# Two-layer encoder trunk: six of the eight column blocks of each MLP's up projection as three pairs of seven block products

## The chip, the cores and the metric

The kernel runs on one core of a Trainium2 chip. The metric is device time in microseconds of one execution, the median of the runs shown. All times below are microseconds unless they are marked ns.

## The reference

A trunk of two layers over 512 tokens of width 1024. Each layer has a token mixer (the first a Mamba-2 scan, the second windowed attention), a cross-attention into 256 memory tokens, and then an MLP. The change touches only the MLP:

```python
D_MODEL, SEQ, D_FF = 1024, 512, 4096

def squared_relu_mlp(u, w_up, w_down):
    return jnp.square(jax.nn.relu(u @ w_up)) @ w_down

# in each of the two layers, h is (1, 512, 1024):
u = rmsnorm(h, norm_mlp_pre[i])
h = h + rmsnorm(squared_relu_mlp(u, w_up[i], w_down[i]), norm_mlp_post[i])
```

So the up projection is 512 x 1024 times 1024 x 4096, and the down projection 512 x 4096 times 4096 x 1024, in float32, twice.

## The kernel before

**Products in three matmuls.** Each float32 operand is split into a high part in the rounded type fp32r and a low part, the rest. A product is three matmuls, high by high, low by high and high by low, into the same PSUM bank. ScalarE makes the high part of a weight panel (`hi`, L708, and `right_hi`, L1118, in the down projection), VectorE the low part as raw minus high (`lo`, L1296, and `right_lo`, L1764).

**Panels and rings.** Weights come in panels of 128 partitions x 2 x 512 numbers, half a megabyte, that SyncE loads into a ring `raw`. The parts go to rings `whi` and `wlo` of four panels. TensorE counts finished panels in `panel_done`; the high part of panel n waits until panel n-4 is done, and both part-making engines run LOOK = 3 panels ahead. A load waits for the low part that frees its slot (`lo_done`). Every engine works through its own list strictly in the order written.

**The up projection before.** The input u lies as `uhi` and `ulo`, 1024 features on partitions by 512 tokens. The 4096 output columns are eight blocks of 512. A block takes four panels; for each panel, four groups of 128 columns (one PSUM bank each, G0 to G3) take two slices of 128 features times three matmuls with 512 tokens as the moving operand, 24 matmuls a panel, 96 a block (L1990). The first block is different: function `split` runs it in two halves of 256 tokens (L2071, 96 matmuls each), so that it can begin while the last tokens of u are still being normalised. Blocks 1 to 7 are a hardware loop on each engine. After a block, VectorE writes relu of a bank into `og` and ScalarE squares it into `hid` (L1745, L1106).

**The down projection** (`product`, `block_product`, L2417 to L2421) is already done as seven block products, M5, M2, M3, M1, M4, M7, M6 in this order, of 8 panels each; a panel is 12 matmuls of 512. Four of them use sums of quarters of the weights, which GpSimd lets the DMA engines build in DRAM (`tsum`, `weight_sum`), one step at each entry of `W0_SUM_AT` and `W1_SUM_AT`, numbers of finished panels. `left_parts` and `left_sums` make parts and sums of hid for it. Its first parts, `early`, lie outside the space of u.

**Around it.** Before an MLP, `boundary` finishes the output projection: norms, h, the transposed u (`turn_u` on TensorE into pairs of banks `U_BANK`, `u_hi` on ScalarE L1040, `u_lo` on VectorE), between the panels of the projection behind it. The gains of the norms (`g_post`, `g_pre`) are rows of 1024 that SyncE broadcasts to all partitions (`gains`, L494 and L496); for the MLP's own post norm that is done ahead of block 4.

Of the kernel before, what the change touches and what calls it, by code (L numbers as in the profile page):

```python
# [58 lines left out]
UP, PROD, DOWN = 8, 7, 14  # L59
B_KV, N_KV = 39, 23  # L60
B_QA, N_QA = 40, 24
B_QB, N_QB = 41, 25
B_Q1, N_Q1 = 42, 26
B_W1, N_W1 = 43, 27
B_F1, N_F1 = 46, 29
# [52 lines left out]
F_W0, F_F0, F_KV, F_QA, F_QB, F_Q1, F_W1, F_F1 = 13, 14, 22, 23, 24, 25, 26, 27  # L118
# [15 lines left out]
SUMS_AT = {(M5, 1): (1, 3), (M2, 3): (2, 0), (M2, 5): (2, 1), (M2, 7): (2, 2), (M3, 1): (2, 3),  # L134
# [6 lines left out]
W0_SUM_AT = tuple(range(54, 64, 2)) + tuple(range(72, 100, 2)) + (104, 108)  # L141
W1_SUM_AT = tuple(range(162, 176, 2)) + tuple(range(190, 216, 2)) + (222, 228, 234, 240)
# [24 lines left out]
def build(nc, a, out):  # L167
    ctx = ExitStack()
    with ctx:
# [10 lines left out]
        def put(name, shape, dt=F32, off=None):  # L180
# [4 lines left out]
            if off is None:  # L185
# [96 lines left out]
                 for c, ats in enumerate(((0, 4), (16, 88)))]  # L282
# [31 lines left out]

        def chunk_of(where, c):

            return hid[:, where[0], where[1], 4 * c:4 * c + 4, :]
# [25 lines left out]
        P_DOWN = (4 * (B_F0 + UP), 4 * (B_F1 + UP))  # L343
        BANKS = {M5: (G[0], G[1]), M2: (G[2], G[3]), M3: (G[0], G[1]), M1: (X[0], X[1]), M4: (G[2], G[3]),
# [53 lines left out]
        down_in = [sem(f"down_in{i}") for i in range(4)]  # L398
# [29 lines left out]
        def _(sp):  # L428
# [92 lines left out]
            def mlp(i, blk):  # L521
                up = view(a["w_up"][i], 0, 8)
                for f in range(2):
                    if f == 1:
                        sp.wait_ge(h_done, 8 * i + 4)
                        sp.wait_ge(u_tok_done, 8 * i + 4)
                        if i == 0:
                            gains("norm_mlp_post", "norm_mix_pre", 0, 1)
                        else:
                            gains("norm_mlp_post", None, 1, None)  # L530
                    with sp.Fori(0, 4) as j:
                        for q in range(4):
                            load(up[q, 4 * f + j], blk + 4 * f + j, q)
                for r in range(PROD):
                    if r in WEIGHT_SUM:
                        for x in range(4):
                            sp.wait_ge(sum_in[x], 16 * WEIGHT_SUM[r][1][i])
                    for q in range(8):
                        n = 8 * r + q
                        sp.wait_ge(lo_done, P_DOWN[i] + n - (1 if n < 2 else 3))  # L540
                        sp.dma_start(down_raw[n % 4][:, :, :], right(i, r, q)).then_inc(down_in[n % 4], 16)
# [3 lines left out]
            for q in range(4):  # L545
                sp.wait_ge(lo_done, 4 * B_KV + q - 3)
                sp.dma_start(down_raw[q][:, :, :], v[q, 0]).then_inc(down_in[q], 16)
# [133 lines left out]
        def _(act):  # L681
# [4 lines left out]
            def hi(blk, q, skip=None):  # L686
# [4 lines left out]
                if isinstance(blk, int) and blk == B_KV:  # L691
                    act.wait_ge(down_in[q], 16 * DOWN + 16)
                    src = down_raw[q]
                else:
                    if skip is None:
                        skip = DOWN + 1 if blk > B_KV else 0
# [13 lines left out]
            def ahead(blk, qs=range(4), skip=None):  # L710
                for q in qs:
                    hi(blk + (q + LOOK) // 4, (q + LOOK) % 4, skip)
# [330 lines left out]

            def boundary(m, nb):
# [11 lines left out]
                if m % 2 == 0:  # L1056
                    norm_out(m, 3)
# [6 lines left out]
                if m % 2 == 0:  # L1064
                    hi(nb, 3)
                u_hi(m, 2)
                u_hi(m, 3)

# [17 lines left out]
            def mlp(i, f0, blk):  # L1086
# [3 lines left out]
                def half_hid(x, b):  # L1090

                    act.activation(hid[:, x, 0, b, :], og[b % 2][:, 0:256], ACT.Square).then_inc(hidsq_done, 1)
# [8 lines left out]

                def squares(f, j):

                    for b in range(4):
                        act.wait_ge(bank_free[b], f0 + 4 * f + j + 1)
                        act.activation(hid[:, :, f, 4 * j + b, :], og[b % 2][:, :].rearrange("p (s n) -> p s n", s=2),  # L1106
                                       ACT.Square).then_inc(hidsq_done, 1)

                for f in range(2):
                    with act.Fori(1 - f, 4 - f) as j:  # L1110
                        ahead(blk + 4 * f + j, skip=(DOWN + 1) * i)
                        squares(f, j)

                def right_hi(n):

                    act.wait_ge(down_in[n % 4], 16 * ((DOWN + 1) * i + n // 4) + 16)
                    act.wait_ge(panel_done, P_DOWN[i] + n - 3)
                    act.activation(whi[n % 4][:, :, :], down_raw[n % 4][:, :, :], ACT.Copy).then_inc(hi_done, 1)  # L1118

                def left_parts(r, c):  # L1120

                    if r in SUM_OF:
                        act.wait_ge(left_sum, 16 * i + 4 * SUM_RANK[SUM_OF[r]] + c + 1)
                    else:
                        act.wait_ge(hidsq_done, 36 * i + (20 if r < M3 else 36))
                    if (r, c) not in ((M5, 0), (M5, 1)) and r < M6:
                        act.wait_ge(panel_done, P_DOWN[i] + max(8 * r + 2 * c - 6, 0))
                    act.activation(left(r, c)[0], chunk_of(LEFT[r], c), ACT.Copy).then_inc(left_hi_done, 1)

# [1471 lines left out]
```

## Time and profile before

| | |
|---|---|
| median of 3 runs | 1295.66 (1294.74 to 1295.89) |
| the profiled execution | 1294.74, its span 1293.0 |
| TensorE matmuls busy | 1281.8 |
| TensorE weight loads busy | 1058.1 |
| VectorE busy | 811.8 |
| ScalarE busy | 656.3 |
| GpSimd busy | 161.5 |
| mean granted TensorE clock | 0.999 |

The span is from the first to the last instruction; the time of the execution holds some 1.7 more around it. Matmuls overlap in the record (a wide one is 0.39 long, and the next begins 0.23 later), so the pace is read from stretches with a count, not from the duration of one.

### The profile page before, as it was taken

The numbers are of one execution on the slowest core, as the hardware profiler recorded it, in microseconds if no ns is written. First come the engines' busy times: TensorE is split into PE (matmuls) and PEld (weight loads), VectorE is DVE, ScalarE is ACT, GpSimd is POOL, SyncE is SP. The second block draws the span as 40 slices with busy tenths as digits, with TensorE's granted clock in tenths as the row PEclk, the third lists the DMA queues.
The fourth block names the chain that finished last, engine by engine and source line by source line (L and its number), as shares of the span: only waits on it lengthen the run. The fifth ranks groups of instructions, "written<-read, shape, count | busy, mean of one in ns | idle before, by whom it ended". The sixth has DMA issues, their size and how long they took to land.

```text
span 1293.0 us, 17991 instructions
## 1 busy us (share of the span) xinstructions
PE 1281.8 (99%) x6743; PEld 1058.1 (82%) x6743; DVE 811.8 (63%) x1160; ACT 656.3 (51%) x1141; POOL 161.5 (12%) x195
## 2 busy tenths in 40 slices
PE   9999999999999999999999999999999999999998
PEld 7777878888778988888888898777788888888886
DVE  5676686888544633346787974776374334478887
ACT  6645455677533423235555744775453323365663
POOL 0056353452000000000000000000000000000000
PEclk9999999999999999999999999999999999999999
DMA  7588775354864468858866527646224678669854
GB/s 247 159 269 267 219 180 152 103 165 131 219 155 99 147 198 202 217 170 217 252 207 192 183 83 174 129 108 158 66 82 122 219 182 208 227 189 246 249 173 153
DMA packets 110367, 230.01 MB, mean 178 GB/s; under 512 B 8134, under 2 KB 18646, under 8 KB 110038
## 3 DMA queue, kind: packets, MB, share of 16 engines
q1 hardware_dynamic: 84240, 159.93, 38.0%
q0 software_dynamic: 21760, 67.11, 24.0%
q10 hardware_dynamic: 4294, 2.00, 0.9%
q8 instruction: 45, 0.74, 0.2%
q14 instruction: 28, 0.23, 0.1%
HBM read 225.69 MB, written 70.04 MB: 229 GB/s over the span
## 4 chain that ended last, share of the span: by engine, by line
PE 93%; DVE 3%; DMA 1%; ACT 1%; issue 1%; DVEq 0%; ACTq 0%
PE G L1990 49%; PE G L2417 4%; PE G L2421 4%; PE G L2419 4%; PE X L2013 3%; PE X L2417 3%; PE X L2419 3%; PE X L2421 3%; PE G L2071 3%; PE X L2071 3%; PE X L1990 3%; PE X L2177 1%; PE X L2186 1%; PE X L2260 1%; DVE conv L1433 1%
## 5 line engine op out<-in xcount | busy, mean ns | idle before, releaser
L1296 DVE TENSOR_TENSOR wlo<-raw,whi 128x1024 fp32r<-128x1024 f32 x143 | 176.9, 1237 | 284.3 <-ACT whi L708 284.1
L1990 PE MATMUL G<-uhi,whi 128*128 128x512 f32 x736 | 294.3, 400 | 1.1 <-DVE sz L1421 0.9
L1990 PE MATMUL G<-uhi,wlo 128*128 128x512 f32 x736 | 287.1, 390 | 0.0
L1990 PE MATMUL G<-ulo,whi 128*128 128x512 f32 x736 | 286.7, 390 | 0.0
L708 ACT ACTIVATE whi<-raw 128x1024 fp32r<-128x1024 f32 x143 | 151.6, 1060 | 244.4 <-PE G L1990 159.3
L1118 ACT ACTIVATE whi<-raw 128x1024 fp32r<-128x1024 f32 x112 | 118.5, 1059 | 122.7 <-PE G L2421 52.0
L1764 DVE TENSOR_TENSOR wlo<-raw,whi 128x1024 fp32r<-128x1024 f32 x112 | 135.7, 1223 | 66.0 <-ACT whi L1118 65.6
L1990 PEld LDWEIGHTS G<-uhi,whi 128*128 128x128 f32 x736 | 138.2, 188 | 32.1 <-issue 2.0
L1990 PEld LDWEIGHTS G<-uhi,wlo 128*128 128x128 f32 x736 | 138.1, 188 | 29.6 <-DVE wlo L1344 0.2
L1990 PEld LDWEIGHTS G<-ulo,whi 128*128 128x128 f32 x736 | 138.3, 188 | 28.5
L608 POOL DMA_DIRECT2D tsum<-in_w_down x32 | 32.9, 1038 | 650.2 <-PE G L1990 536.6
L2417 PE MATMUL G<-whi,left_hi 128*128 128x512 f32 x224 | 87.1, 389 | 0.0
L2419 PE MATMUL G<-whi,left_lo 128*128 128x512 f32 x224 | 87.1, 389 | 0.0
L2421 PE MATMUL G<-wlo,left_hi 128*128 128x512 f32 x224 | 87.1, 389 | 0.0
L651 POOL TENSOR_SCALAR csrow<-csrow,small 128x128 f32<-128x128 f32 x96 | 83.6, 1005 | 8.1 <-DMA csrow<-cs_rows 7.9
L1106 ACT ACTIVATE hid<-og 128x512 f32 (+1 forms) x56 | 34.7, 632 | 47.8 <-DVE og L1745 47.8
L1771 DVE TENSOR_TENSOR left_lo<-hid,left_hi 128x1024 fp32r<-128x1024 f32 x44 | 53.7, 1219 | 0.0
L2417 PE MATMUL X<-whi,left_hi 128*128 128x512 f32 x128 | 49.8, 389 | 0.0
L2419 PE MATMUL X<-whi,left_lo 128*128 128x512 f32 x128 | 49.8, 389 | 0.0
L2421 PE MATMUL X<-wlo,left_hi 128*128 128x512 f32 x128 | 49.8, 389 | 0.0
L2421 PEld LDWEIGHTS G<-wlo,left_hi 128*128 128x128 f32 x224 | 42.0, 188 | 8.8
L2419 PEld LDWEIGHTS G<-whi,left_lo 128*128 128x128 f32 x224 | 42.0, 188 | 8.7
(371 smaller groups left out, 2471.5 us busy)
## 6 DMA issues: line engine op xcount, KB each, us to landing
tsum<-in_w_down POOLq DMA_DIRECT2D x48, 1024.0 KB, 10.4
raw<-in_w_up SPq DMA_DIRECT2D x64, 512.0 KB, 3.9
raw<-tsum SPq DMA_DIRECT2D x64, 512.0 KB, 4.0
raw<-in_w_down SPq DMA_DIRECT2D x48, 512.0 KB, 4.8
raw<-in_ssd_w_in SPq DMA_DIRECT2D x20, 512.0 KB, 4.3
raw<-in_w_mem_kv SPq DMA_DIRECT2D x16, 512.0 KB, 3.7
raw<-in_ssd_w_out SPq DMA_DIRECT2D x16, 512.0 KB, 4.2
raw<-in_swa_w_in SPq DMA_DIRECT2D x16, 512.0 KB, 4.5
```

The source lines that it names most:

```text
L651: seg = ps.tensor_scalar(csrow[v % 3][:, h, :], csrow[v % 3][:, h, :], small[:, R_SUM, x:x + 1], 0.0, ALU.subtract, ALU.min)
L708: act.activation(whi[q][:, :, :], src[:, :, :], ACT.Copy).then_inc(hi_done, 1)
L1118: act.activation(whi[n % 4][:, :, :], down_raw[n % 4][:, :, :], ACT.Copy).then_inc(hi_done, 1)
L1296: dve.tensor_tensor(wlo[q][:, :, :], src[:, :, :], whi[q][:, :, :].bitcast(F32), ALU.subtract).then_inc(lo_done, 1)
L1764: dve.tensor_tensor(wlo[n % 4][:, :, :], down_raw[n % 4][:, :, :], whi[n % 4][:, :, :].bitcast(F32), ALU.subtract).then_inc(lo_done, 1)
L1771: dve.tensor_tensor(lo_at, chunk_of(LEFT[r], c), hi_at.bitcast(F32), ALU.subtract).then_inc(left_lo_done, 1)
L1990: mm = pe.matmul(o, st, mv, start=(kt == 0 and fresh and not go_on), stop=(q == total - 1 and k == 1), skip_group_check=True)
L2013: mm = pe.matmul(o, st, mv, start=False, stop=(x == 3 and k == 1), skip_group_check=True)
L2071: mm = pe.matmul(o, st, mv, start=(q == 0 and k == 0 and fresh), stop=(q == 3 and k == 1), skip_group_check=True)
L2417: pe.matmul(o, hi_at[:, kt, rows], whi[s][:, k, :], start=(fresh and q == 0 and k == 0), stop=False, skip_group_check=True)
L2419: pe.matmul(o, lo_at[:, kt, rows], whi[s][:, k, :], start=False, stop=False, skip_group_check=True)
L2421: mm = pe.matmul(o, hi_at[:, kt, rows], wlo[s][:, k, :], start=False, stop=(q == 7 and k == 1), skip_group_check=True)
```

## The change

Column blocks 0 and 1 stay as they are, but the two halves of block 0 swap banks. Blocks 2 to 7 become three pairs. For a pair, u is cut in 2 x 2 quarters (256 tokens by 512 features), the weights in 2 x 2 (512 features by 512 columns), and the four output quarters come from seven products P1, P5, P6, P2, P7, P3, P4 of 256 tokens by 512 features by 512 columns:

- Four of them take a sum of input quarters (S1 to S4), built once per MLP. For this ScalarE copies u out of PSUM as well, unsplit (`u_copy` to `u_raw`), VectorE adds (`s_add`), and both make parts (`s_hi`, `s_lo`).
- Four take a difference of weight quarters, which VectorE makes in place in the raw panels (`up_add`). The ring of raw panels grows to eight.
- A product has 2 panels of 24 matmuls, with 256 tokens moving. P1 goes to banks X0, X1; ScalarE copies it to G2, G3, and P6 accumulates on the copy; P2 accumulates on P1 itself. P5 goes to X2, X3 and is copied to SBUF (`p5_kept`); VectorE writes P1+P6 plus P5 back to X2, X3, where P3 accumulates; P7 accumulates in G2, G3, then VectorE forms an output with P5, and P4 accumulates on the same banks.
- relu is on ScalarE for the pairs, from PSUM into `hid`, and the square in place; for blocks 0 and 1 VectorE writes relu straight into `hid`. `og` is no longer used there.
- The three pairs are written out, not looped, on all engines. A pair has 14 panels but 15 numbers of the ring (the last one of a pair counts twice in all but the last pair). So UP is 13 instead of 8, and the tables of panel numbers move.
- SyncE: the loads of a pair's panels are issued as the panels of the pair before come free; `gains` moves from ahead of block 4 to ahead of the ninth load (n == 8) of the down projection, behind a wait for the fourth panel of M5.
- GpSimd's weight sums are every fourth panel instead of every second in the pairs.

```diff
-UP, PROD, DOWN = 8, 7, 14
+PROD, UP, DOWN = 7, 13, 14
+PAIRS, STEPS = 3, 14
-W0_SUM_AT = tuple(range(54, 64, 2)) + tuple(range(72, 100, 2)) + (104, 108)
-W1_SUM_AT = tuple(range(162, 176, 2)) + tuple(range(190, 216, 2)) + (222, 228, 234, 240)
+W0_SUM_AT = tuple(range(54, 64, 2)) + (72, 74) + tuple(range(77, 121, 4)) + (121, 124, 128)
+W1_SUM_AT = tuple(range(182, 196, 2)) + (208, 210) + tuple(range(213, 257, 4)) + (262, 268, 274, 280)
...
# SyncE
-                for f in range(2):
-                    if f == 1:
-                        sp.wait_ge(h_done, 8 * i + 4)
-                        sp.wait_ge(u_tok_done, 8 * i + 4)
-                        if i == 0:
-                            gains("norm_mlp_post", "norm_mix_pre", 0, 1)
-                        else:
-                            gains("norm_mlp_post", None, 1, None)
-                    with sp.Fori(0, 4) as j:
-                        for q in range(4):
-                            load(up[q, 4 * f + j], blk + 4 * f + j, q)
+                for j in range(2):
+                    for q in range(4):
+                        load(up[q, j], blk + j, q)
...
+                for g in range(PAIRS):
+                    first = 4 * blk + up_panel(g - 1, 0)
+                    if g == 0:
+                        sp.wait_ge(panel_done, 4 * blk)
+                    for q in range(2):
+                        if g > 0:
+                            sp.wait_ge(up_sum, 24 * i + 8 * (g - 1) + SUM_IN[P4] + q + 1)
+                        block_panel("11", g, q)
+                    for role, r in (("12", P7), ("22", P3), ("21", P4)):
+                        for q in range(2):
+                            if g > 0:
+                                sp.wait_ge(lo_done, first + 2 * r + q + 1)
+                            elif q == 0 and role != "21":
+                                sp.wait_ge(lo_done, 4 * blk + (7 if role == "12" else 8))
+                            block_panel(role, g, q)
...
+                        if n == 8:
+                            sp.wait_ge(panel_done, P_DOWN[i] + 4)
+                            sp.wait_ge(h_done, 8 * i + 4)
+                            sp.wait_ge(u_tok_done, 8 * i + 4)
+                            if i == 0:
+                                gains("norm_mlp_post", "norm_mix_pre", 0, 1)
+                            else:
+                                gains("norm_mlp_post", None, 1, None)
+                        sp.dma_start(down_raw[n % 4][:, :, :], right(i, r, q)).then_inc(ring_in[n % 4], 16)
# ScalarE
+                    if k == 2 * P5:
+                        up_after(g, 2 * P1 + 1)
...
+                        for t in range(2):
+                            copied = act.activation(B_BANKS[t][:, :], A_BANKS[t][:, :], ACT.Copy)
+                        copied.then_inc(p_copied, 1)
+                    ng, nk = up_next(g, k, LOOK)
+                    if ng < PAIRS:
+                        up_hi(ng, nk)
+                    else:
+                        right_hi(nk)
+                    if k == 0 and g > 0:
+                        c21_out(g - 1)
+                        square_out(g - 1, C12)
+                    elif k == 1 and g > 0:
+                        square_out(g - 1, C21)
+                    elif k == 2 * P6:
+                        up_after(g, 2 * P5 + 1)
...
+                            copied = act.activation(p5_kept[:, t, :], C_BANKS[t][:, :], ACT.Copy)
# VectorE
+                    if k == 2 * P2:
+                        up_after(g, 2 * P6 + 1)
+                        dve.wait_ge(p_copied, 2 * (PAIRS * i + g) + 2)
+                        for t in range(2):
+                            added = dve.tensor_tensor(C_BANKS[t][:, :], B_BANKS[t][:, :], p5_kept[:, t, :], ALU.add)
+                        added.then_inc(c_made, 1)
...
+                    if k in (0, 1):
+                        up_add(g, P6, k)
+                    elif k in (3, 4):
+                        up_add(g, P7, k - 3)
+                    elif k in (5, 7):
+                        up_add(g, P4, (k - 5) // 2)
+                    elif k >= 12 and g + 1 < PAIRS:
+                        up_add(g + 1, P5, k - 12)
+                    ng, nk = up_next(g, k, LOOK)
+                    if ng < PAIRS:
+                        up_lo(ng, nk)
# TensorE
-                with pe.Fori(1, UP) as j:
-                    gemm(N_F[i] + j, blk + j, 4, weights_still(u_of), u_wait(U0[2 * i + 2]), bank(f0 + j))
+                gemm(N_F[i] + 1, blk + 1, 4, weights_still(u_of), u_wait(U0[2 * i + 2]), second_free)
+                def up_product(g, r):
+                    hi_u, lo_u = up_left(r)
+                    for q in range(2):
+                        n = 4 * blk + up_panel(g, 2 * r + q)
+                        s = n % 4
+                        pe.wait_ge(lo_done, n + up_fill(g, 2 * r + q))
+                        for y in range(4):
+                            o = UP_BANKS[r][y // 2][:, 256 * (y % 2):256 * (y % 2) + 256]
+                            cols = slice(P * y, P * y + P)
+                            for k in range(2):
+                                kt, fresh = 2 * q + k, r in (P1, P5) and (q, y % 2, k) == (0, 0, 0)
+                                pe.matmul(o, whi[s][:, k, cols], hi_u[:, kt, :], start=fresh, stop=False,
+                                          skip_group_check=True)
+                                pe.matmul(o, whi[s][:, k, cols], lo_u[:, kt, :], start=False, stop=False,
+                                          skip_group_check=True)
+                                mm = pe.matmul(o, wlo[s][:, k, cols], hi_u[:, kt, :], start=False,
+                                               stop=(q == 1 and k == 1), skip_group_check=True)
+                        mm.then_inc(panel_done, up_fill(g, 2 * r + q))
```

## Rows read from the trace of the kernel before

**Rows 1.** The page's first part: busy us, share and instructions by engine.
```profile
PE 1281.8 (99%) x6743; PEld 1058.1 (82%) x6743; DVE 811.8 (63%) x1160; ACT 656.3 (51%) x1141; POOL 161.5 (12%) x195
```

**Rows 2.** The page's chain that ended last, shares by engine.
```profile
PE 93%; DVE 3%; DMA 1%; ACT 1%; issue 1%; DVEq 0%; ACTq 0%
```

**Rows 3.** The same chain in order of time, first MLP: start, us, what, count.
```profile
435.41 11.52 PE X L2071 x96
446.93 152.35 PE G L1990 x672
```

**Rows 4.** Windows of the first MLP: split block, its second half, block 1, the rest.
```profile
422.00:447.00 25.00, 25.00 (x228) 24.52 (x227) 16.37 (x24) 12.63 (x22) 0.00 (x0) 1.00 0.37 119
435.40:446.90 11.50, 11.50 (x98) 11.50 (x97) 4.62 (x6) 4.66 (x7) 0.00 (x0) 1.00 0.28 90
447.00:469.00 22.00, 22.00 (x98) 18.21 (x97) 8.38 (x12) 7.48 (x11) 1.05 (x2) 1.00 0.66 215
469.00:599.00 130.00, 130.00 (x575) 107.66 (x574) 49.78 (x53) 40.69 (x49) 9.14 (x12) 1.00 0.77 206
```
Columns: stretch, us, then busy us and count of TensorE matmuls, TensorE weight loads, VectorE, ScalarE and GpSimd, the granted clock, the DMA engines' share and GB/s.

**Rows 5.** The page's groups for the two weight parts: busy, mean ns | idle before.
```profile
L1296 DVE TENSOR_TENSOR wlo<-raw,whi 128x1024 fp32r<-128x1024 f32 x143 | 176.9, 1237 | 284.3 <-ACT whi L708 284.1
...
L708 ACT ACTIVATE whi<-raw 128x1024 fp32r<-128x1024 f32 x143 | 151.6, 1060 | 244.4 <-PE G L1990 159.3
```

**Rows 6.** Timeline of VectorE, operations back to back: start, duration.
```profile
646.71 1.29 DVE L1802 TENSOR_TENSOR w_sum<-G,w_sum 128x512 f32<-128x512 f32 x2
647.91 1.22 DVE L1758 TENSOR_TENSOR hid<-hid 128x1024 f32<-128x1024 f32 x1
649.04 1.23 DVE L1764 TENSOR_TENSOR wlo<-raw,whi 128x1024 fp32r<-128x1024 f32 x1
```

**Rows 7.** Timeline of ScalarE, around the split block, and back to back.
```profile
422.28 0.60 ACT L1019 ACTIVATE junk<-X 128x512 f32<-128x512 f32 x1 [1.62 <-PE X L2013]
...
433.10 1.09 ACT L1040 ACTIVATE uhi<-X 128x512 fp32r<-128x512 f32 x2 [2.61 <-PE X L2045]
...
438.38 1.06 ACT L708 ACTIVATE whi<-raw 128x1024 fp32r<-128x1024 f32 x1 [1.27 <-PE X L2071]
...
623.59 1.04 ACT L1128 ACTIVATE left_hi<-hid 128x1024 fp32r<-128x1024 f32 x1
624.54 1.06 ACT L1147 ACTIVATE w_sum<-G 128x512 f32<-128x512 f32 x2
625.49 1.06 ACT L1118 ACTIVATE whi<-raw 128x1024 fp32r<-128x1024 f32 x1
```

**Rows 8.** Timeline of SyncE's issues: the gains, and M2's first load.
```profile
482.75 2.51 SPq L494 DMA_DIRECT2D g_post<-in_norm_mlp_post  x1
485.31 0.43 SPq L496 DMA_DIRECT2D g_pre<-in_norm_mix_pre  x1
...
606.42 18.91 SPq L541 DMA_DIRECT2D raw<-tsum  x8
```

**Rows 9.** DMA issues from 599 to 622: KB each, median us to landing.
```profile
raw<-tsum SPq DMA_DIRECT2D x7, 512.0 KB, 7.7
tsum<-in_w_down POOLq DMA_DIRECT2D x2, 1024.0 KB, 12.6
```

**Rows 10.** DMA issues from 482 to 490.
```profile
raw<-in_w_up SPq DMA_DIRECT2D x2, 512.0 KB, 5.4
g_post<-in_norm_mlp_post SPq DMA_DIRECT2D x1, 512.0 KB, 7.3
g_pre<-in_norm_mix_pre SPq DMA_DIRECT2D x1, 512.0 KB, 6.7
```

**Rows 11.** Waits from 469 to 599: total us, times, longest.
```profile
ACT whi L708 <- DMA raw<-in_w_up: 6.5, 1, 6.5
```

**Rows 12.** Instruction packets: 422 to 447, then all of 469 to 599.
```profile
q8 instruction: 2, 0.03, 0.6%
...
q14 instruction: 3, 0.02, 0.1%
```
Columns: packets, MB, share of 16 engines. In the second window q14 is the only instruction queue with packets.

More of the change, by code:

```diff
@@ L1100, in mlp @@
                     half_hid(1, b)
[L1102 to L1128, printed above, removed]
-                hi(blk + 7, 3, (DOWN + 1) * i)
-                left_parts(M5, 0)
-                right_hi(0)
-                left_parts(M5, 1)
-                right_hi(1)
-                right_hi(2)
-                squares(1, 3)
+                hi(blk + 1, 3)
+                s_hi(P5)
+                up_hi(0, 0)
+                s_hi(P6)
+                up_hi(0, 1)
+                s_hi(P3)
+                up_hi(0, 2)
+                for b in range(4):
+                    second_hid(b)
+                for g in range(PAIRS):
+                    for k in range(STEPS):
+                        up_step(g, k)
                 for r in range(PROD):
@@ L1747, in mlp, with half_relu, second_relu @@
-                with dve.Fori(1, 4) as j:
-                    ahead(blk + j)
-                    relus(0, j)
+                def half_relu(x, b):
+                    bank = (G[2 + b // 2] if x else X[b // 2])[:, 256 * (b % 2):256 * (b % 2) + 256]
+                    dve.tensor_scalar(hid[:, x, 0, b, :], bank, 0.0, None,
+                                      ALU.max).then_inc(half_free if x else bank_free[b], 1)
+                def second_relu(b):
+                    group_ready(dve, N_F[i] + 1, 4 * (blk + 1) + 4, b)
+                    dve.tensor_scalar(hid[:, :, 0, 4 + b, :], G[b][:, :].rearrange("p (s n) -> p s n", s=2), 0.0, None,
+                                      ALU.max).then_inc(bank_free[b], 1)
@@ new lines, in s_add @@
+                def s_add(n):
+                    u = u_raw[i]
+                    a11, a12, a21, a22 = (u[:, kh, 0:4, t] for t in (slice(0, 256), slice(256, 512)) for kh in range(2))
+                    s1, s2, s4, s3 = (s_raw[i][y][:, :, :] for y in range(4))
+                    out_at, x, y, op = ((s1, a21, a22, ALU.add), (s2, s1, a11, ALU.subtract),
+                                        (s3, a11, a21, ALU.subtract), (s4, a12, s2, ALU.subtract))[n]
+                    dve.wait_ge(u_raw_done, 4 * i + 4)
+                    if n in (1, 3):
+                        dve.wait_ge(s_sum, 4 * i + n)
+                    dve.tensor_tensor(out_at, x, y, op).then_inc(s_sum, 1)
```

327 lines of the change are left out of this document (267 added, 60 removed).

## Prediction

> **What bounds the kernel now.** I read the page's first two parts, then the chain that ended last, then windows over the first MLP, then the timelines of ScalarE, VectorE and SyncE where the change touches them. TensorE is busy 1281.8 of 1293.0 us [rows 1], in the MLP at the upper of its two clock levels, 2.4 GHz (granted clock 1.00) [rows 4], and the chain is 93% TensorE [rows 2]. Inside the MLPs there is no gap at all: 96 narrow matmuls fill 11.52 us and the 672 wide ones behind them 152.35 us [rows 3]. So a matmul less is time less, unless something else becomes late. VectorE is busy 49.78 and ScalarE 40.69 of 130 us of the loop over blocks [rows 4]: both have room.
>
> **TensorE, the main term.** A wide matmul (512 tokens) costs 152.35/672 = 0.2267 us, a narrow one (256 tokens) 11.52/96 = 0.1200 us [rows 3]. Half the columns cost 53%, not 50%: 2 x 0.1200 is 5.9% over 0.2267. A pair of blocks is now 2 x 96 = 192 wide matmuls, 43.53 us. The change makes of it 7 products of 2 panels of 24 narrow matmuls, 336 in all, 40.32 us. That is 3.21 us a pair, and 19.3 us over the six pairs of both MLPs. The split block and block 1 keep their matmuls. Bounds of this term: at the 53% price 19.3; at exactly half of the wide one's time it would be 32.7. I take 19.3, since it is the very same form of matmul. In that narrow stretch the weight loads are busy 11.50 of 11.50 us [rows 4]: each narrow matmul has a new 128-column weight and only 0.12 us to hide it in.
>
> The Trainium skill (TensorE: Matmul & The Clock Gate, Back-to-back issue gap) gives N/2.4 + 2.5 ns for a lone stream of matmuls. By an estimate from it 256 columns cost 109.2 ns and 512 cost 215.8, the six pairs would save 28.4 us. The rows disagree with both (120.0 and 226.7 ns), so the sum goes by them.
>
> **Work that moves to the other engines, per pair (40.3 us, 14 steps of 2.88 us).** VectorE: 14 low parts and 8 weight differences, all 128x1024; back to back they start 1.14 us apart [rows 6], 25.1 us. Four 512-wide additions with one PSUM operand at 0.60 us [rows 6], 2.4 us. Sum 27.5 of 40.3 us. ScalarE: 14 high parts and 4 squares of 1024 at 0.95 us apart, 4 PSUM copies and 8 relus of 512 at about 0.5 [rows 7], together 17.1 + 6.1 = 23.2 us. The worst single VectorE step is two 1024-wide operations and, in one step, two additions more: about 2.4 us of 2.88. The third pair adds two left sums and two left parts, 4.6 us. What is removed, the staging of relus in og with ScalarE's squares waiting on it, was off the path. I cost all this at nothing, and the cover is the ring: the high part of panel k+3 starts when panel k-1 has ended, needs 1.06 + 1.23 us and about 0.2 of semaphores [rows 5], and is wanted 8.6 us later. So some 6 us of slack, 3.3 at a pair's first panels, where a skipped ring number makes two high parts wait for the last panel of the pair. The bank steps (P1 copied before P6, P5 kept, the sums ready before P7 and P4) have at least one whole product, 5.76 us, against about 1.3 us of copying or adding. If the cover is gone: the pair's gain is 3.21 us over 14 steps, so a mean delay of 0.23 us a step eats it.
>
> **Loads of the pairs.** Each pair still fetches 8 half-megabyte panels. They are issued in the middle five steps of the pair before, 14 us, and used up to 28 us after. In the loop the queues move 206 GB/s with the weight sums of GpSimd under way [rows 4], and loads land in 5.4 to 7.7 us in two crowded windows [rows 9, 10]. The nearest need is the difference for P5, which has 13 us for three loads. Nothing, or up to 1 us a pair.
>
> **The input copies.** Eight more PSUM copies of 512 on ScalarE around each split block, about 0.53 us each. The first two fit into the 1.62 us in which it waits before L1019, the next two delay the third tile's high part by about 0.3 us and end before 433.10, where it had sat idle 2.61 us; the last four fit before the next high part, which waits for TensorE until 438.38 [rows 7]. TensorE's second half starts on time, at 435.41 [rows 3]. The four input sums and their eight parts have block 1's 21.8 us to hide in, where VectorE was busy 8.38 of 22 us [rows 4]; by my count it gets to about 17. Nothing; 1 us at most.
>
> **The step that costs: the gains moved past the first loads of M2.** Before, SyncE issued g_post and g_pre in the middle of the projections: 2.51 and 0.43 us of its time [rows 8], landing in 7.3 and 6.7 us [rows 10], and ScalarE once waited 6.5 us for a load in that loop [rows 11], with 5.44 us a panel to cover it. Now they stand in SyncE's queue ahead of the ninth load of the down projection, and wait for the fourth panel of M5. Call M5's start T; a panel there is 12 wide matmuls, 2.72 us. Before, load 8 was issued at 606.42, T + 7.3 [rows 8]. Now it is T + 10.9 (four panels) + 2.5 + 0.4 + 0.2 = T + 14.0 in the first MLP, T + 13.6 in the second (no g_pre). It is wanted at T + 21.8, less 2.5 us for its two parts: it must land within 5.3 us. Loads in that very place took 7.7 us in the median, beside a weight sum that takes 12.6 [rows 9], and the first MLP again has a weight sum issued at the fourth panel, with a megabyte of gains ahead. Bounds: 3.5 us (no stall) and 10 (a stall of 4.7). I take 7.6, a stall of 2.3 us in the first MLP. In the second no weight sum falls there (they are at the sixth panel on) and 5.4 us, as for the loads around the gains now [rows 10], leaves 0.1 us; I count nothing. Behind load 8 stand 9 to 11, each wanted 2.72 us later than the one before and landing about 2 apart, so the stall is paid once. Also at M5's start ScalarE has two relus and two squares more, 3 us; the fifth panel's parts are then ready near T + 8.5 to 9.7 against T + 10.9: nothing.
>
> **Sum against the profiled execution.** Its own time is 1294.74 (span 1293.0, and 1.7 around it). 1294.74 - 19.3 + 2.3 = 1277.7. The median of the runs is 0.92 above that run, so 1278.6.
>
> **The rivals.**
> 1. Late loads at both M2 starts: 4.7 + 2 us instead of 2.3. For it: 7.7 us median [rows 9] and 3 us of VectorE work that grows at M5. Gives 1283.0.
> 2. The pairs lose time: operands or loads late at each pair's start or in the steps with three VectorE operations. Six pairs at 1 to 3 us: 1285 to 1296. Against it: the slack of 3 us or more everywhere. At 3.2 us a pair the whole gain is gone and the time is that of before.
> 3. The other side, slower: TensorE's instructions. The loop over blocks is fetched once: in its 130 us no packet runs at all on q8, the instruction queue that I take for TensorE's [rows 12], while the straight-line split block takes 2 packets for its 455 instructions [rows 4, 12]. The change writes 2016 loads and matmuls per MLP in a straight line, at 240 instructions in 14.4 us. At the split block's 228 a packet that is 9 packets per MLP, 18 in all. From 1.1 us of wait at each (19.3/18) the change is slower than before; at 2 us it gives 1278.6 + 36 = 1315. Against it: the narrow split block also lives on such packets and shows none of this in 25 us. The Trainium skill (Advanced Engine Details and Errata, ISA Cache) names lines of 256 instructions and only two of them, which agrees with the packets here; whether one line ahead is enough no row shows beyond those 25 us.
> 4. Faster still: the narrow matmul in a long run comes nearer to half the wide one, as the skill's formula above would have it: 28.4 us saved, 1269.5. Against it: every one of 96 at 0.120.
>
> **How the numbers follow.** What a measurement of this kernel can tell from no change is about 0.2%, 2.6 us: same is 1293.1 to 1298.3. Forecast 0.62 (its own range 1276 to 1281.5: no stall to 5 us). Rival 1 0.15 (to 1284). Rival 2 0.13, of which 0.05 within 0.2% and 0.02 beyond. Rival 3 0.07 (0.06 of it slower). Rival 4 0.03. Faster 0.87, same 0.05, slower 0.08. The range from 1275.5 to 1285 holds the forecast, rival 1 and the lower end of rival 2, about 0.8.
>
> **What would show it.** In the profile after: narrow matmuls of the pairs 0.120 us apart, a pair from P1 to P4 in 40.3 us without idle TensorE; VectorE near 70% and ScalarE near 60% busy there; M5 starting 9.6 us earlier in the first MLP; a wait of ScalarE for a load of the sums, then TensorE idle 1 to 4 us, at the first M2 and hardly at the second. Wrong it would be with idle before P1, P5 or P6 of a pair, with narrow matmuls in spurts between instruction packets, or with a matmul pace over 129.6 ns (43.53/336), where the products save nothing.

## The result and the profile after

The changed kernel takes 1284.68 us in the median of 5 runs (1283.47 to 1288.36), beside 1295.85 (1294.74 to 1296.45, 5 runs) for the kernel before in the same comparison. The ratio is 0.992 with a 95% interval of 0.9904 to 0.9937: faster by 0.8%, 11.2 us. I had forecast 1278.6, 17 us faster. By the ratio the time is 0.992 x 1295.66 = 1285.3, 0.3 us above the range given (to 1285.0). So the direction was right, a third of the gain is missing, and the time lies just outside the range.

**Where the time went, by stages.** The edges are the first narrow matmul of each split block and the first matmul of M5, read from TensorE's timeline, and the end of the span.

| stage, us | before | after | difference |
|---|---|---|---|
| start to the split block of the first MLP | 422.08 | 424.70 | +2.62 |
| first MLP: split block to M5 | 177.03 | 167.42 | -9.61 |
| M5 to the next split product (down projection) | 154.07 | 159.41 | +5.34 |
| up to the second MLP's split block | 204.12 | 204.07 | -0.05 |
| second MLP: split block to M5 | 177.02 | 167.42 | -9.60 |
| M5 to the end | 158.68 | 158.68 | 0.00 |
| span | 1293.0 | 1281.7 | -11.3 |

The two up projections gave 19.2 us, as forecast (19.3). The down projection of the first MLP gave back 5.3, where I had counted 2.3. The stretch before the MLP, whose instructions the change leaves nearly as they were, shows 2.6 more.

**The pairs.** A window of 120 us over the pairs of the first MLP (columns as in [rows 4]):

```profile
471.00:591.00 120.00, 120.00 (x1001) 119.96 (x1000) 88.01 (x82) 73.22 (x91) 8.09 (x11) 1.00 0.67 183
```

TensorE is busy all 120 us and gets through 1001 narrow matmuls, 0.120 us each, at granted clock 1.00. VectorE stands at 73% and ScalarE at 61%, up from 38% and 31% [rows 4]. The page's first part, to set beside [rows 1], and the instruction queues of its third part:

```profile
PE 1267.2 (99%) x7607; PEld 1086.3 (85%) x7607; DVE 910.4 (71%) x1236; ACT 736.9 (57%) x1249; POOL 161.2 (13%) x195
...
q8 instruction: 61, 1.00, 0.3%
q14 instruction: 31, 0.25, 0.1%
```

**The stall.** M5 starts at 592.12, so T = 592.12. SyncE's timeline of the same stretch as in [rows 8]:

```profile
603.43 0.34 SPq L567 DMA_DIRECT2D g_post<-in_norm_mlp_post  x1
603.82 0.42 SPq L569 DMA_DIRECT2D g_pre<-in_norm_mix_pre  x1
604.28 19.12 SPq L642 DMA_DIRECT2D raw<-tsum  x7
```

GpSimd's timeline:

```profile
595.34 1.03 POOL L709 DMA_DIRECT2D tsum<-in_w_down  x1 [10.34 <-PE G L2764]
603.95 1.01 POOL L709 DMA_DIRECT2D tsum<-in_w_down  x1 [7.58 <-PE G L2764]
```

ScalarE's:

```profile
614.25 1.06 ACT L1307 ACTIVATE whi<-raw 128x1024 fp32r<-128x1024 f32 x1 [8.95 <-DMA raw<-tsum]
618.43 1.06 ACT L1307 ACTIVATE whi<-raw 128x1024 fp32r<-128x1024 f32 x1 [3.13 <-DMA raw<-tsum]
...
624.73 1.06 ACT L1307 ACTIVATE whi<-raw 128x1024 fp32r<-128x1024 f32 x1 [3.11 <-DMA raw<-tsum]
```

TensorE's:

```profile
613.68 0.39 PE L2764 MATMUL G<-wlo,left_hi 128*128 128x512 f32 x1
616.66 0.47 PE L2760 MATMUL G<-whi,left_hi 128*128 128x512 f32 x1 [2.59 <-issue]
...
617.43 0.57 PE L2760 MATMUL G<-whi,left_hi 128*128 128x512 f32 x1
617.80 0.63 PE L2762 MATMUL G<-whi,left_lo 128*128 128x512 f32 x1
618.22 0.63 PE L2764 MATMUL G<-wlo,left_hi 128*128 128x512 f32 x1
...
621.08 0.40 PE L2760 MATMUL G<-whi,left_hi 128*128 128x512 f32 x1
...
626.30 0.39 PE L2764 MATMUL G<-wlo,left_hi 128*128 128x512 f32 x1
627.10 0.50 PE L2760 MATMUL G<-whi,left_hi 128*128 128x512 f32 x1 [0.41 <-DVE wlo L2031]
```

Read from top to bottom, with the first column: the load that M2 waits for, load 8, is issued at 604.28 and in use at 614.25, 10.0 us later. TensorE's matmuls, which should start 0.23 apart, leave a hole from 613.68 to 616.66, 2.75 us over the normal step. Then twelve matmuls take from 616.66 to 621.08, 4.42 us where 12 x 0.2267 = 2.72 is the usual time: 1.70 us more. A load further on is late again, and the step from 626.30 to 627.10 is 0.57 too long. Together 5.0 of the 5.3 us. ("issue" in the hole is only what the profile can't name; ScalarE's row names the load.) Three windows around it:

```profile
592.30:604.00 11.70, 11.70 (x53) 9.65 (x53) 7.94 (x7) 10.32 (x12) 1.08 (x2) 1.00 0.99 252
604.00:614.00 10.00, 10.00 (x45) 8.01 (x43) 4.73 (x5) 1.30 (x2) 0.96 (x1) 1.00 0.99 260
614.00:622.00 8.00, 5.41 (x18) 4.24 (x18) 3.70 (x4) 4.12 (x4) 1.01 (x1) 0.79 1.09 282
```

The DMA engines are full from M5's start on. And the granted clock falls to 0.79 in the third window: the matmuls 0.427 us apart, 512 columns each, are at 1.2 GHz, the lower of the two levels. That is where the 1.70 us come from. DMA issues from 598 to 616 (columns as in [rows 9]):

```profile
tsum<-in_w_down POOLq DMA_DIRECT2D x2, 1024.0 KB, 13.7
raw<-tsum SPq DMA_DIRECT2D x4, 512.0 KB, 13.8
g_post<-in_norm_mlp_post SPq DMA_DIRECT2D x1, 512.0 KB, 4.8
g_pre<-in_norm_mix_pre SPq DMA_DIRECT2D x1, 512.0 KB, 5.8
```

In the second MLP, SyncE and ScalarE at the same place:

```profile
1134.32 0.34 SPq L567 DMA_DIRECT2D g_post<-in_norm_mlp_post  x1
1134.71 13.07 SPq L642 DMA_DIRECT2D raw<-tsum  x8
```

```profile
1139.81 1.06 ACT L1307 ACTIVATE whi<-raw 128x1024 fp32r<-128x1024 f32 x1 [3.61 <-DMA raw<-tsum]
```

With no weight sum under way the load is in use 5.1 us after its issue, at T + 16.8 (M5 starts at 1123.02), and TensorE never waits: the stage from M5 to the end has not grown.

### The profile page after: what moved, and what is told of

Same layout as the page of the kernel before. It is cut to its first block, busy times and chain, and to the rows that moved or that the text cites. A ratio compares the mean times of both kernels' runs of the same rounds, so it can differ in the third digit from the quotient of the medians.

```text
span 1281.7 us, 19423 instructions
## 1 busy us (share of the span) xinstructions
PE 1267.2 (99%) x7607; PEld 1086.3 (85%) x7607; DVE 910.4 (71%) x1236; ACT 736.9 (57%) x1249; POOL 161.2 (13%) x195
## 4 chain that ended last, share of the span: by engine, by line
PE 89%; DMA 4%; DVE 3%; ACT 2%; issue 1%; SPq 0%; DVEq 0%; ACTq 0%
PE G L2272 28%; PE G L2760 4%; PE G L2762 4%; PE G L2764 4%; PE X L2723 4%; PE X L2721 4%; PE X L2719 4%; PE X L2295 3%; PE X L2760 3%; PE X L2762 3%; PE X L2764 3%; PE X L2357 3%; PE G L2357 3%; PE G L2723 3%; PE G L2719 3%; PE G L2721 3%
## 5 line engine op out<-in xcount | busy, mean ns | idle before, releaser
L1503 DVE TENSOR_TENSOR wlo<-raw,whi 128x1024 fp32r<-128x1024 f32 x95 | 117.9, 1241 | 129.4 <-ACT whi L808 129.2
L2031 DVE TENSOR_TENSOR wlo<-raw,whi 128x1024 fp32r<-128x1024 f32 x112 | 135.2, 1221 | 54.1 <-ACT whi L1307 53.6
L2272 PE MATMUL G<-uhi,whi 128*128 128x512 f32 x352 | 145.0, 412 | 1.5 <-DVE sz L1628 1.3
L1964 DVE TENSOR_TENSOR wlo<-raw,whi 128x1024 fp32r<-128x1024 f32 x84 | 102.7, 1222 | 58.2 <-ACT whi L1225 57.7
L2272 PE MATMUL G<-uhi,wlo 128*128 128x512 f32 x352 | 137.7, 391 | 0.0
L2272 PE MATMUL G<-ulo,whi 128*128 128x512 f32 x352 | 137.3, 390 | 0.0
L752 POOL TENSOR_SCALAR csrow<-csrow,small 128x128 f32<-128x128 f32 x96 | 83.4, 1008 | 9.1 <-DMA csrow<-cs_rows 9.0
L2272 PEld LDWEIGHTS G<-uhi,whi 128*128 128x128 f32 x352 | 66.1, 188 | 17.7 <-issue 2.1
L2272 PEld LDWEIGHTS G<-uhi,wlo 128*128 128x128 f32 x352 | 66.0, 188 | 14.7 <-DVE wlo L1551 0.2
L2272 PEld LDWEIGHTS G<-ulo,whi 128*128 128x128 f32 x352 | 66.3, 188 | 13.5
L1976 DVE TENSOR_TENSOR raw<-raw,raw 128x1024 f32<-128x1024 f32 x48 | 58.5, 1218 | 0.0
L2723 PE MATMUL X<-uhi,wlo 128*128 128x256 f32 x192 | 54.3, 283 | 0.0
L2719 PE MATMUL X<-s,whi 128*128 128x256 f32 x192 | 54.3, 283 | 0.0
L2721 PE MATMUL X<-s,whi 128*128 128x256 f32 x192 | 54.3, 283 | 0.0
```

What stands on the lines that cost most here:

```text
L1503: dve.tensor_tensor(wlo[q][:, :, :], src[:, :, :], whi[q][:, :, :].bitcast(F32), ALU.subtract).then_inc(lo_done, 1)
L1964: dve.tensor_tensor(wlo[n % 4][:, :, :], up_right(g, r, q), whi[n % 4][:, :, :].bitcast(F32), ALU.subtract).then_inc(lo_done, up_fill(g, k))
L2031: dve.tensor_tensor(wlo[n % 4][:, :, :], down_raw[n % 4][:, :, :], whi[n % 4][:, :, :].bitcast(F32), ALU.subtract).then_inc(lo_done, 1)
L2272: mm = pe.matmul(o, st, mv, start=(kt == 0 and fresh and not go_on), stop=(q == total - 1 and k == 1), skip_group_check=True)
L2719: pe.matmul(o, whi[s][:, k, cols], hi_u[:, kt, :], start=fresh, stop=False, skip_group_check=True)
L2721: pe.matmul(o, whi[s][:, k, cols], lo_u[:, kt, :], start=False, stop=False, skip_group_check=True)
```

## The experiments

The times are medians, with the ratio to the kernel before in the same comparison, whose median was 1296.4 to 1296.6. "Up" is the stage from split block to M5, "down" that from M5 to the next split product, both of the first MLP. e1 to e4 ran together, e5 to e8 together, e9 by itself.

**e1: the gains out of M2's way.** From the changed kernel:

```diff
-                        if n == 8:
+                        if n == 32:
```

> The changed kernel, with the two gain loads (one in the second MLP) issued ahead of load 32 of the down projection instead of load 8, so that load 8 no longer waits for the fourth panel of M5. Theory A (the gains and their wait are what makes the first loads of M2 late): the idle of 2.6 us at M2's start in the first MLP is gone, and with it the slow matmuls behind it and the second short stall; from M5's start to the keys-and-values block the first MLP takes about 154.3 us instead of 159.4, and the whole about 5 us less than the changed kernel, 1279.5. Rival B (the queues are full there because of the weight sums at the first, fourth and eighth panel of M5): load 8 still lands late, some of the stall stays, and the whole gets 0 to 2 us better.

Measured: 1278.67 us (1277.72 to 1282.35, 5 runs), ratio 0.9861 (0.9837 to 0.9885). Up 167.41, down 154.10. Load 8 was issued at 601.36; ScalarE:

```profile
608.37 1.06 ACT L1307 ACTIVATE whi<-raw 128x1024 fp32r<-128x1024 f32 x1 [2.59 <-DMA raw<-tsum]
```

M5 starts at 592.60, so the issue is at T + 8.8 and the load in use at T + 15.8, well ahead of T + 19.3 (T + 21.8, when M2 begins, less 2.5 us for its two parts). Two things changed here: the issue is 3.4 us earlier, because the wait for M5's fourth panel has gone with the gains, and beside the weight sums alone the load is in use 7.0 us after it. The whole 5.3 us are gone. The wait and the transfers of the gains were not tried apart. By an estimate from these rows either would do: issued at T + 8.8, even a load of 10.0 us is in use at T + 18.8, and issued at T + 12.2, one of 7.0 us at T + 19.2, both ahead of T + 19.3, the second only just.

**e2: the weight sums out of M2's way.** From the changed kernel:

```diff
-W0_SUM_AT = tuple(range(54, 64, 2)) + (72, 74) + tuple(range(77, 121, 4)) + (121, 124, 128)
+W0_SUM_AT = tuple(range(54, 64, 2)) + (72, 74) + tuple(range(77, 121, 4)) + (136, 140, 144)
```

> The changed kernel, with the last three weight sums of the first MLP at panels 136, 140 and 144 instead of 121, 124 and 128; the gains stay ahead of load 8. Theory A: load 8 is still issued no sooner than 11 us into M5, behind a megabyte of gains; it lands in 5 to 6 us instead of 10, so about 1 us or less of stall is left: whole about 4 us better than the changed kernel, 1280.5. Theory B: all of the stall goes, the same number. So what tells A from B is e1; what this run tells is whether the two have to meet: if both e1 and this one remove nearly all of the stall, neither alone makes it. A third view, that the sums only move: a new stall of 1 to 3 us where they now fall, in M3 and M1.

Measured: 1279.35 us (1277.77 to 1279.61), ratio 0.9854 (0.9833 to 0.9876). Up 167.42, down 154.10. SyncE and ScalarE:

```profile
605.62 13.37 SPq L642 DMA_DIRECT2D raw<-tsum  x8
```

```profile
611.54 1.06 ACT L1307 ACTIVATE whi<-raw 128x1024 fp32r<-128x1024 f32 x1 [4.90 <-DMA raw<-tsum]
```

The issue is at T + 12.2 again (M5 starts at 593.46), and beside the gains alone the load is in use 5.9 us later, at T + 18.1. Again the stall is gone in full, where I had expected up to 1 us of it to be left.

**e3: both.** The two edits above together.

> Both edits, gains ahead of load 32 and the last three sums at 136, 140, 144. Theory A: as with the gains alone, 1279.5, within 1 us. Theory B: 1279.5 here, against 1283 or more with the gains alone. If the new places of sums and gains collide there, 1 to 3 us more.

Measured: 1279.37 us (1278.33 to 1280.61), ratio 0.9858 (0.9837 to 0.988); up 167.42, down 154.10. No more than either alone: e1, e2 and e3 can't be told apart. Neither the gains (their transfers with the wait ahead of them) nor the sums make the stall by themselves; it takes both. The Trainium skill says (DMA: Bandwidth & Descriptors, Issuing engines are not separate DMA queues) that transfers of all issuing engines end up on the same 16 DMA engines and interleave there. The load's three times from issue to use agree: 5.9 us beside the gains, 7.0 beside the sums, 10.0 beside both.

**e4 and e5: the changed kernel and the kernel before once more**, one run each with no edit.

> The changed kernel once more, for a second profile. The opening up to the first MLP's split block took 424.9 us in the first profile of it against 422.3 before, with the same instructions there. Theory C (chance of the execution: when loads land in the opening): this one lies anywhere from 422 to 426. Rival D (the new program slows the opening itself, by how it lies in memory): 424.9 again within half a us. The pairs should again take 121.0 us without a gap, and the stall at M2's start should be there again, 3 to 8 us in all.

> The kernel before once more, for a second profile. Its opening up to the first split block took 422.1 us; the five profiles of the changed kernel and its variants so far took 424.7 to 426.8. Theory C (chance of the execution): this one may lie anywhere from 422 to 427. Rival D (the new program has a longer opening of its own): 422 to 423 again.

Measured: e4 1283.37, up 167.42, down 159.07. TensorE's timeline:

```profile
613.79 0.39 PE L2764 MATMUL G<-wlo,left_hi 128*128 128x512 f32 x1
617.31 0.77 PE L2760 MATMUL G<-whi,left_hi 128*128 128x512 f32 x1 [3.12 <-issue]
617.87 0.63 PE L2762 MATMUL G<-whi,left_lo 128*128 128x512 f32 x1
...
620.76 0.40 PE L2764 MATMUL G<-wlo,left_hi 128*128 128x512 f32 x1
```

The stall is there in a second execution, with the load in use after 10.5 us. Its parts differ: a hole of 3.29 us over the normal step, then eight matmuls in 3.45 us instead of 1.81, 1.64 more, and no second hole at all, although the weight sums stand where they stood.

e5 1297.55, with up 177.03 and down 154.07 as before, but a start of 424.95 us instead of 422.08. The starts of the eleven profiled executions: the kernel before and its two variants (e6, e7) 422.08, 424.95, 425.00, 426.40; the changed kernel and its variants 424.70, 424.81, 425.19, 426.04, 426.07, 426.37, 426.84. So most of the 2.6 us in the first line of the stage table is the luck of one execution: the profile on which I had built had the shortest start of all. Whether a microsecond or two of it comes from the change is another question, taken up below.

**e6: the loop written out.** The kernel before, with TensorE's loop over blocks 1 to 7 unrolled, for rival 3:

```diff
-                with pe.Fori(1, UP) as j:
+                for j in range(1, UP):
```

> The kernel before, with only TensorE's loop over the blocks 1 to 7 of both MLPs written out: 672 matmuls and as many weight loads per MLP in a straight line, more instruction packets, nothing else. If instructions in a straight line cost anything at wide matmuls: up to 1 us a packet, some 10 us. I expect the same time as before within 0.1%, and the up projection's 177.0 us unchanged. Rival D for the opening: if the length or place of the written-out program is what lengthens the opening, it is 424 to 427 us here too and the whole 2 to 4 us slower than before.

Measured: 1297.62 us (11 runs), ratio 1.0005 (0.9996 to 1.0014). Up 177.02. The chain in order of time and the instruction queues from 451 to 600:

```profile
449.84 152.35 PE G L1990 x672
```

```profile
q8 instruction: 5, 0.08, 0.2%
q14 instruction: 2, 0.02, 0.0%
```

Where the loop had no packet on q8 [rows 12], there are now 5, which also shows that q8 is TensorE's, and the 672 matmuls take the same 152.35 us [rows 3]. Instruction packets cost nothing here. The median is 1.0 us above that of before, and the interval holds both no difference and 1.8 us.

**e7: the narrow matmul by itself.** The kernel before, with the wide matmuls of blocks 1 to 7 cut in two of 256 tokens, no products saved:

```diff
+            def weights_still_by_half(b, s, k, kt):
+                cols, todo = slice(P * b, P * b + P), []
+                for x in range(2):
+                    toks = slice(256 * x, 256 * x + 256)
+                    o, uh, ul = G[b][:, toks], uhi[:, kt, toks], ulo[:, kt, toks]
+                    todo += [(o, whi[s][:, k, cols], uh, x == 0), (o, whi[s][:, k, cols], ul, False),
+                             (o, wlo[s][:, k, cols], uh, False)]
+                return todo
...
-                    gemm(N_F[i] + j, blk + j, 4, weights_still(u_of), u_wait(U0[2 * i + 2]), bank(f0 + j))
+                    gemm(N_F[i] + j, blk + j, 4, weights_still_by_half, u_wait(U0[2 * i + 2]), bank(f0 + j))
```

> The kernel before, with every matmul of 512 tokens in blocks 1 to 7 cut in two of 256 (same loop, same operands, same bank, same products). This prices the narrow matmul by itself: at 0.1200 us against 0.2267 a block of 96 wide ones becomes 192 narrow ones, 23.04 instead of 21.76 us, 1.28 us more in each of 14 blocks, 17.9 us in all: 1313.8. If a narrow one in a long run came to half the wide one, 1295.9; if the short time for each weight load were not enough beside the busy queues, 1330 or more.

Measured: 1315.05 us (1314.62 to 1316.98), ratio 1.014 (1.0124 to 1.0155), up 185.96: 8.93 us more per MLP. The chain in the second MLP:

```profile
995.38 161.28 PE G L1990 x1344
```

161.28/1344 is 0.1200 us, over fourteen times as many matmuls as [rows 3] had. Seven products for eight save 5.44 us of a pair's 43.53 by the count of columns; 336 x (0.1200 - 0.2267/2) = 2.24 of them go to the narrow form, and 3.2 are left. The time fits what was expected (17.9 us more in the whole; 2 x 8.93 measured in the stages).

**e8: how near the pairs are to VectorE.** The changed kernel, with the low part made a second time in steps 3 to 10 of a pair (8 operations of 1.14 us, 9.1 us a pair; the second copy computes nothing new):

```diff
+                    if 3 <= k < 11:
+                        dve.tensor_tensor(wlo[n % 4][:, :, :], up_right(g, r, q), whi[n % 4][:, :, :].bitcast(F32),
+                                          ALU.subtract).then_inc(zeros_done, 1)
+                        dve.wait_ge(zeros_done, 8 * (PAIRS * i + g) + k - 1)
```

> The changed kernel, with eight of the fourteen low parts of each pair made twice on VectorE (steps 3 to 10, three operations of 1.14 us instead of two in four of these steps, and a semaphore between the two). VectorE then has some 37 of 40.3 us of a pair. Theory A (the ring hides it; what is wanted is the mean): the pairs stay at 121.0 us per MLP, the whole within 1 us of the changed kernel's 1284.7. Rival: a run of overfull steps eats the three panels of lead and TensorE waits, 1 to 5 us a pair, 1291 to 1315.

Measured: 1294.01 us (1292.44 to 1297.9, 10 runs), ratio 0.9983 (0.9973 to 0.9992). Up 172.01 and 171.89: 4.6 and 4.5 us more, 1.5 a pair. Window from 470 to 600, then a wait of the list of waits, then VectorE's timeline and TensorE's:

```profile
470.00:600.00 130.00, 126.86 (x1030) 124.97 (x1029) 118.27 (x110) 76.58 (x95) 8.09 (x11) 1.00 0.63 173
```

```profile
PE G L2723 <- DVE X L1992: 3.1, 3, 1.6
```

```profile
535.81 1.23 DVE L1968 TENSOR_TENSOR wlo<-raw,whi 128x1024 fp32r<-128x1024 f32 x1
536.95 1.29 DVE L1992 TENSOR_TENSOR X<-G,p_kept 128x512 f32<-128x512 f32 x2
```

```profile
537.21 0.28 PE L2727 MATMUL X<-uhi,wlo 128*128 128x256 f32 x1
538.29 0.39 PE L2723 MATMUL G<-uhi,whi 128*128 128x256 f32 x1 [0.80 <-DVE X L1992]
```

I had expected that the ring hides the extra work; it doesn't. VectorE is 91% busy over the stretch, and TensorE loses time although VectorE still has 9% over: the room is elsewhere in the pair, for in the 5 us from 536 on VectorE is busy 4.97. It is late first with the two additions into X that P7 waits for, in the steps where three operations of 1.14 us fill more than the 2.88 us of a step and use up the lead. So the mechanism of rival 2 is real, but here it took 18 points more of VectorE than the change asks for.

**e9: one weight sum moved.** The changed kernel without a sum at M5's first panel, the one that my prediction had overlooked; the sum at its fourth panel and the gains stay:

```diff
-W0_SUM_AT = tuple(range(54, 64, 2)) + (72, 74) + tuple(range(77, 121, 4)) + (121, 124, 128)
+W0_SUM_AT = tuple(range(54, 64, 2)) + (72, 74) + tuple(range(77, 121, 4)) + (124, 128, 132)
```

> The new program with one thing changed: the last three weight sums of the first MLP stand at panels 124, 128 and 132 instead of 121, 124 and 128, so that none is issued at M5's first panel and M2's first load shares its flight with the one of M5's fourth panel alone, as in the recorded prediction. The gains keep their place. Theory A (the stall of 5.2 us in the first MLP is made by the gains meeting the sums; the sum at M5's first panel, which the prediction left out, is what turned 2.3 us into 5.3): M5 to the split of keys and values 154.1 + about 2.3 = 156.4 us (155 to 157.5), time about 1281 to 1282. Rival A1 (one sum in flight is enough for the whole stall, and only the speed of the load was mis-sized): 158.5 to 159.5 us as in the new program, time 1284. Rival A2 (it takes two sums in flight; with one there is no stall at all): 154.1 to 154.6 us, time 1279. The projections stay at 167.42 us by every theory, and the opening lies anywhere from 424 to 427.

Measured: 1282.44 us (1282.11 to 1284.37, 4 runs), ratio 0.9889 (0.9872 to 0.9905). Down 158.82: a stall of 4.75 us, close to the whole. GpSimd, SyncE, ScalarE and TensorE:

```profile
604.87 1.03 POOL L709 DMA_DIRECT2D tsum<-in_w_down  x1 [18.50 <-PE G L2764]
```

```profile
605.65 19.80 SPq L642 DMA_DIRECT2D raw<-tsum  x8
```

```profile
615.84 1.06 ACT L1307 ACTIVATE whi<-raw 128x1024 fp32r<-128x1024 f32 x1 [9.17 <-DMA raw<-tsum]
```

```profile
615.05 0.39 PE L2764 MATMUL G<-wlo,left_hi 128*128 128x512 f32 x1
618.26 0.47 PE L2760 MATMUL G<-whi,left_hi 128*128 128x512 f32 x1 [2.82 <-issue]
...
622.21 0.40 PE L2762 MATMUL G<-whi,left_lo 128*128 128x512 f32 x1
```

The load is in use after 10.2 us, as with two sums. The hole is 2.98 us over the normal step, and the ten matmuls behind it take 3.95 us instead of 2.27, 1.68 more. My theory said 2.3, the rival 4.4 to 5.4: the rival stands. The overlooked sum was not the cause; the one sum that I had counted, with the gains, is enough. The second small hole (0.57 us) is missing here, but it is missing in e4 too, where no sum was moved, so it can't be put down to the overlooked sum.

## Why the prediction was right in direction and 6 us off

**Right, and to a tenth.** TensorE's main term: 19.3 us forecast, 19.2 measured, and the up stages are the same in every variant of the changed kernel but e8, which loads VectorE more. Its price of a narrow matmul held for 2016 of them (1008 in each MLP) and in e7. The work on the other engines cost nothing (VectorE 73% against "near 70%", ScalarE 61% against 60%), nor did the loads of the pairs, the input copies and the unrolled instructions. The stage from M5 to the end in the second MLP was forecast unchanged, and is, to 0.01 us; the load had 2.5 us to spare there, where the prediction gave 0.1 (its own terms make 0.3).

**Wrong: the size of the step "the gains moved past the first loads of M2".** Place, cause and the contrast between the two MLPs were right. The term was 2.3 us and measured 5.3 (5.0 in e4; e1 to e3: removing either side gives it all back). Piece by piece:

- Issue of load 8: T + 14.0 in the prediction, T + 12.2 measured. SyncE went on at T + 11.3 instead of 10.9, but the issue of g_post took 0.34 us and not the 2.51 of [rows 8].
- Landing, read as the time from issue to use: 7.6 forecast, 10.0 to 10.5 measured, at the far bound that I had named (10). I had taken the price from a place with sums but no gains; the sums alone give 7.0 (e1), the gains alone 5.9 (e2), both 10. The errors in issue and landing nearly cancel, which is luck: in use at T + 22.1 against T + 21.6, a hole of 2.75 us against 2.3.
- What stood in no line of the sum: TensorE does not come back from the hole at full clock. The matmuls behind it cost 1.70 us more (1.64 in e4, 1.68 in e9), at a granted clock of 0.79 over 8 us. This is the largest part of the 3.0 us missed.
- "The stall is paid once": in the profiled execution a load further on was late again by 0.57 us; in e4, the same program, it was not. What decides it is open. I had also overlooked a weight sum, at M5's first panel (panel 121), and counted only the one at the fourth; taking it away left the stall nearly whole (e9).

**Open: the base.** The sum started from the time of one profiled execution, with 0.92 us added to reach the median. That execution had the shortest start of eleven (422.08 against 424.7 to 426.8). Against the changed kernel's profiled run the sum is short by 1283.47 - 1277.7 = 5.8 us: 3.0 the stall, 2.6 the start, and 0.1 the pairs. But a lucky start of one execution can't explain the medians, which the 0.92 us had already reached: the kernel before measured 1295.85 where 1295.66 was assumed. Less the 19.2 us and with each run's own stall, the median of before gives 0.5 to 2.7 us less than the medians of the changed kernel and its variants show. In e1 to e3, which have no stall, 1296.57 - 19.2 = 1277.4 is below all fifteen executions (1277.72 the fastest). In the first comparison the stages account for a ratio of 0.989, and the interval begins at 0.9904; in e8 they account for 0.996, and it begins at 0.9973. In e1, e2, e3 and e9 the interval holds what the stages give.

For each kernel one can take its profiled stages behind the start from the recorded span of every execution. By this estimate, which supposes that those stages repeat, the median start is 423.9 us over 39 executions of the kernel before and 425.2 to 425.8 in e1, e2 and e3. So some 1 to 2 us of the miss look like a longer start, for which the sum had no term. Which part of the program would lengthen it wasn't tried apart; e6, where only TensorE's loop is written out, gives 425.0, but its ratio holds no difference.

**The rivals.** Rival 1 (late loads at both M2 starts, 1283.0) came nearest in the number and not in the mechanism: the second MLP has no stall. Rival 2 (the pairs lose time) is not there, but e8 shows its mechanism at 91% of VectorE. Rival 3 (slower through instruction packets) fell: q8 has 16 packets more than before (61 above against the 45 below), 8 of them over the pairs of the first MLP, where TensorE is busy without idle, and e6 shows nothing for 5 packets where none were. (The prediction's 1.1 us a packet for no gain at all leaves out its own stall; with it the break-even is 17.0/18 = 0.94.) The line of the page of before:

```profile
q8 instruction: 45, 0.74, 0.2%
```

The Trainium skill (Advanced Engine Details and Errata, ISA Cache) names two lines of 256 instructions. The same list gives TensorE 128 KB of cache where a line has 16 KB, so two lines may not be its number. How many lines are filled ahead no run here shows; at 240 instructions in 14.4 us no wait for them is seen.

Rival 4 (a narrow matmul near half of a wide one) fell with e7: 0.1200 us each, as in the short stretch of before. An estimate by the formula of the Trainium skill (TensorE: Matmul & The Clock Gate, Back-to-back issue gap) is 109.2 ns; neither the short stretch nor the long one bears it out.

## What to carry to other kernels

When a transfer is moved to another place in a queue, list everything in flight there from all issuing engines, and price the load that is wanted next beside all of it: a load took 5.9 us beside one kind of traffic, 7.0 beside the other and 10 beside both. Price a hole of some 3 us on TensorE at more than its length, since the clock came back only matmuls later: 2.75 us of hole cost 4.45. And do not take the base from one profiled execution without asking which stage of it scatters; here a second profile of the kernel before would have shown 2.9 us in a stage that the change hardly touches. The version that beats both kernels is a single constant away (e1, 1278.67, or e2, 1279.35; e1 and e2 can't be told apart).

## What the runs showed of the hardware that I had not expected

- After an idle stretch of 2.6 to 3.1 us in an otherwise fully busy engine, six or seven matmuls ran about 0.43 us apart instead of 0.23; the granted clock was 0.79 over 8 us around them in three executions (the changed kernel, e4, e9). In the changed kernel the first three behind the hole still ran near the old pace, in e4 none did. The shorter holes brought no such stretch: 0.57 us in the changed kernel, and 1.76 us in e8, where the narrow matmuls were 0.22 and then 0.12 us apart again:

```profile
578.97 0.28 PE L2727 MATMUL X<-uhi,wlo 128*128 128x256 f32 x1
580.85 0.39 PE L2723 MATMUL G<-uhi,whi 128*128 128x256 f32 x1 [1.59 <-DVE X L1992]
581.07 0.28 PE L2725 MATMUL G<-ulo,whi 128*128 128x256 f32 x1
581.19 0.29 PE L2727 MATMUL G<-uhi,wlo 128*128 128x256 f32 x1
```

- The issue of the same broadcast row took SyncE 2.51 us in one place [rows 8] and 0.34 in the other (603.43 and 1134.32 above): the transfer by itself does not set it. What in the place does, no run here shows.
- The gains, as large as a load each, landed in 4.8 and 5.8 us, while the four loads issued behind them took 13.8 in the median (e9: 3.8 and 5.3 against 12.6). Whether it is the place in the queue or the kind of transfer that was served in less than half the time, no run here shows.
